# Four-input weight sum of each folded gate and up projection made by GpSimd's two-input addition instead of VectorE's

## The diff under test

The sum leaves VectorE's program in all three sets of a network and goes into GpSimd's, with the same operands and the same signal; GpSimd waits for the LOWER quarter to have landed, for the sum of three, and for the split of LOWER. In GpSimd's program the three sums of a network stand behind the scale of the norm ahead of that network. In the first network of each layer of the second stack they stand ahead of the loads of the attention's small weights, which waited for unit 28 of 42 before.

```diff
+            def four_sum(f, k):
+
+                pool.wait_ge(fold_landed[LOWER], 16 * (fold_index(f, k) + 1))
+                pool.wait_ge(fold_made[THREE_SUM], fold_index(f, k) + 1)
+                pool.wait_ge(lo_ready, ffns[f][0] + FOLD_AT[k][1] + 1)
+                pool.tensor_tensor(fold_raw[LOWER][:, :], fold_raw[LEFT][:, :], fold_raw[LOWER][:, :], ALU.add)\
+                    .then_inc(fold_made[FOUR_SUM], 1)
+
+            def four_sums(f):
+                for k in range(FOLDS):
+                    four_sum(f, k)
...
                 norm(3 + 4 * l)
+                four_sums(l)
                 norm_halves(4 + 4 * l)
...
                 norm(9 + 3 * l)
 
+                four_sums(2 + 2 * l)
                 pool.wait_ge(unit_used, ffns[2 + 2 * l][0] + UP_AT[8] + 1)
...
                 norm(11 + 3 * l)
+                four_sums(3 + 2 * l)
...
-                def four_sum(k):
-
-                    landed(k, LOWER)
-                    dve.wait_ge(fold_made[THREE_SUM], fold_index(f, k) + 1)
-                    dve.wait_ge(lo_ready, u0 + FOLD_AT[k][1] + 1)
-                    dve.tensor_tensor(fold_raw[LOWER][:, :], fold_raw[LEFT][:, :], fold_raw[LOWER][:, :], ALU.add)\
-                       .then_inc(fold_made[FOUR_SUM], 1)
...
                 split_lo(u0 + FOLD_AT[0][3])
-                four_sum(0)
                 split_lo(u0 + FOLD_AT[0][4])
...
                 split_lo(u0 + FOLD_AT[1][3])
-                four_sum(1)
                 hidden_rest(5)
...
                 first_gate(2)
-                four_sum(2)
                 split_lo(u0 + FOLD_AT[2][4])
```

## The program it belongs to

```python
# first stack
gu = h @ w_gate_up[i]
f = (jax.nn.silu(gu[..., :D_FF]) * gu[..., D_FF:]) @ w_down[i]
...
# second stack, twice in each layer
def swiglu(x, wg, wu, wd):
    return (jax.nn.silu(x @ wg) * (x @ wu)) @ wd
```

## The kernel as it stood

| what | before |
|---|---|
| median of 3 runs | 1568.18 us (1566.9 to 1568.26) |
| profiled execution, its span | 1566.42 us, 1564.6 us |
| TensorE busy | 1543.8 us (99%) |
| VectorE busy | 1330.9 us (85%) |
| ScalarE busy | 989.4 us (63%) |
| GpSimd busy | 93.4 us (6%) |
| the 18 sums of the change on VectorE (L1837) | 41.1 us, 2282 ns each |
| TensorE's granted clock, mean | 0.999 |
| waits of TensorE that the profile names, twelve kinds added up | 12.7 us |

### Its profile

One profiled execution on the slowest core, in us unless ns is written; L12 is line 12 of the kernel. 1 busy time (PEld: TensorE's weight loads), 2 busy tenths in 40 slices (PEclk: granted clock), 3 DMA queues, 4 the chain that ended last, 5 costly groups with the idle time before them and its releaser, 6 DMA issues.

```text
span 1564.6 us, 21205 instructions
## 1 busy us (share of the span) xinstructions
PE 1543.8 (99%) x8276; PEld 1278.9 (82%) x8276; DVE 1330.9 (85%) x1438; ACT 989.4 (63%) x1382; POOL 93.4 (6%) x184
## 2 busy tenths in 40 slices
PE   9999999999999999999999999999999999999998
PEld 7778888877888888888877888888888887788886
DVE  6869999787999989999658599998999766789997
ACT  7756666675666666666558466665655656666565
POOL 1000000040000000020030000000002003000000
PEclk9999999999999999999999999999999999999999
DMA  8326663624765356575440365637458352074551
GB/s 296 132 81 242 242 215 100 199 81 134 255 222 185 132 177 239 190 255 168 169 135 2 112 241 213 228 119 258 156 207 261 121 186 82 2 254 156 211 214 54
DMA packets 150771, 270.84 MB, mean 173 GB/s; under 512 B 4968, under 2 KB 73824, under 8 KB 150672
## 3 DMA queue, kind: packets, MB, share of 16 engines
q1 hardware_dynamic: 147696, 261.87, 48.8%
q0 software_dynamic: 2544, 7.09, 1.7%
q10 hardware_dynamic: 432, 0.53, 0.1%
HBM read 268.42 MB, written 1.05 MB: 172 GB/s over the span
## 4 chain that ended last, share of the span: by engine, by line
PE 93%; DVE 4%; ACT 2%; issue 1%; DMA 0%; POOL 0%; SPq 0%; POOLq 0%; DVEq 0%; ACTq 0%
PE pair L2778 13%; PE bank L2654 8%; PE bank L2655 8%; PE bank L2656 8%; PE pair L2867 7%; PE pair L2868 7%; PE pair L2871 7%; PE pair L2782 7%; PE bank L2748 6%; PE bank L2721 3%; PE pair L3135 2%; PE bank L3186 1%; PE bank L3156 1%; PE pair L2654 1%; PE pair L2922 1%; PE pair L2655 1%
## 5 line engine op out<-in xcount | busy, mean ns | idle before, releaser
L1646 DVE TENSOR_TENSOR w_lo<-raw,w_hi 128x2048 fp32r<-128x2048 f32 (+2 forms) x185 | 419.3, 2275 | 58.5 <-ACT w_hi L1013 57.3
L1013 ACT ACTIVATE w_hi<-raw 128x2048 fp32r<-128x2048 f32 (+2 forms) x189 | 358.7, 1904 | 100.8 <-PE bank L2656 46.8
L1013 ACT ACTIVATE w_hi<-fold_raw 128x2048 fp32r<-128x2048 f32 x108 | 206.9, 1916 | 72.8 <-PE pair L2782 32.9
L1646 DVE TENSOR_TENSOR w_lo<-fold_raw,w_hi 128x2048 fp32r<-128x2048 f32 x108 | 245.7, 2283 | 1.6 <-ACT w_hi L1013 1.1
L2778 PE MATMUL pair<-xt,w_hi 128*128 128x512 f32 x912 | 221.7, 394 | 0.1
L2654 PE MATMUL bank<-w_hi,hid_hi 128*128 128x512 f32 x528 | 206.5, 391 | 0.0
L2655 PE MATMUL bank<-w_hi,hid_lo 128*128 128x512 f32 x528 | 205.7, 390 | 0.0
L2656 PE MATMUL bank<-w_lo,hid_hi 128*128 128x512 f32 x528 | 205.6, 389 | 0.0
L2778 PEld LDWEIGHTS pair<-xt,w_hi 128*128 128x128 f32 x912 | 167.7, 188 | 33.3 <-issue 0.5
L2782 PEld LDWEIGHTS pair<-xt,w_lo 128*128 128x128 f32 x912 | 118.1, 191 | 5.2
L2782 PE MATMUL pair<-xt,w_lo 128*128 128x256 f32 x912 | 119.7, 283 | 0.0
(11 more groups left out here) (355 smaller groups left out, 2572.3 us busy)
## 6 DMA issues: line engine op xcount, KB each, us to landing
raw<-in_ffn_wd SPq DMA_DIRECT2D x44, 1024.0 KB, 5.2
fold_raw<-in_w_gate_up SPq DMA_DIRECT2D x24, 1024.0 KB, 9.1
fold_raw<-in_ffn_wg SPq DMA_DIRECT2D x24, 1024.0 KB, 9.1
fold_raw<-in_ffn_wu SPq DMA_DIRECT2D x24, 1024.0 KB, 7.4
raw<-in_w_down SPq DMA_DIRECT2D x22, 1024.0 KB, 5.0
raw<-in_w_in SPq DMA_DIRECT2D x21, 1024.0 KB, 5.2
raw<-in_w_gate_up SPq DMA_DIRECT2D x20, 1024.0 KB, 5.1
raw<-in_ffn_wg SPq DMA_DIRECT2D x20, 1024.0 KB, 5.4
```

Source lines behind the costliest of these rows:

```text
L1013: act.activation(w_hi[u % RING][:, 0:filled(u)], raw_of(u)[:, 0:filled(u)], ACT.Copy)\
L1646: dve.tensor_tensor(w_lo[s][:, 0:filled(u)], raw_of(u)[:, 0:filled(u)], w_hi[s][:, 0:filled(u)].bitcast(F32), ALU.subtract)\
```

## Timing with the edit

Slower: a run takes 4.2% more time than it did.

The kernel became slower: 1634.2 us median (1628.45 to 1634.96, 4 runs) against 1568.16 us before, a ratio of 1.0415 (95% interval 1.0391 to 1.0439). That is 66 us more, 3.7 us for each of the 18 moved sums.

A forecast was written before the change was run, and what follows sets the result against it. The prediction took TensorE to bound the kernel where the change acts, busy 1543.8 us of a 1564.6 us span. From 1568.2 us it took off about 0.7 for small gaps: 1567.5 us, within 1564 to 1571 us.

The forecast's parts named there:

- No gain from relieving VectorE: Feed-forward networks: taking 18 sums of 2.28 us, 41 us, from VectorE gains only 0 to 2 us from small gaps.
- The sum is slower on GpSimd but in time: Sum of 2048 columns on GpSimd: 4.9 to 11.4 us, ending before ScalarE rounds it, 14.2 us after LOWER's split.
- Later loads of the small attention weights do no harm: Loads of the small attention weights: some 25 us later, still ahead of the attention.
- VectorE isn't held up by GpSimd: VectorE beside GpSimd's additions: not visibly held up, as a split in the attention took 2.29 us beside them.
- TensorE names no wait on these splits, so VectorE doesn't hold it: Feed-forward networks: no TensorE wait on whole-unit splits or weight sums, so VectorE, though 85% busy, doesn't hold TensorE back.
- The strongest rival: GpSimd ahead only once VectorE runs dry: seventh unit 1.3 us late, 18 times, 23 us; slower by over 0.2%: chance 0.14.

## Looking back

### Why the prediction was wrong

The main cause: while GpSimd adds two tiles in SBUF, VectorE can't run an operation with both inputs in SBUF. Each of the 18 sums held one VectorE operation of 2.28 us up: twelve times the split (the making of a unit's low part) of the down product's weights, which TensorE needed next and which lasted 5.64 to 5.76 us; in the first set of each network another split (6.10 us) or another sum (6.71 to 6.73 us). With only 32 of the 2048 columns added on GpSimd, everything else as changed, the kernel took 1567.7 us and no split lasted over 2.30 us; with the whole sum it took 1634.2 us.

- *No gain from relieving VectorE.* Right. The forecast was 0 to 2 us; with the sum gone from VectorE and almost nothing on GpSimd the ratio to before was 1.0001 (0.9992 to 1.0011).
- *The sum is slower on GpSimd but in time.* Right that it is in time. The estimate was 4.9 to 11.4 us for one sum; it lasted 4.6 us undisturbed, just under that, and 8.70 us at most, and in the first set of the first network it was done 7.9 us before ScalarE took it. Made to start one split later, it made the kernel faster (1593.1 us), not slower.
- *Later loads of the small attention weights do no harm.* Right: with only 32 columns added they came 13 us later than before (709.6 against 696.1; the forecast said some 25), and that kernel lost nothing.
- *VectorE isn't held up by GpSimd.* This step failed, and with it the prediction. It rested on one VectorE split of 2.29 us that ran beside a group of GpSimd additions before the change. The price was paid on the other side, and the trace of before shows it when the eight additions are taken one by one (minimum/median/maximum ns; then the addition beside the split, with the one behind it):

```profile
L869 POOL TENSOR_TENSOR blk<-kcv_t,pe_t x8: 448/453/2605, 806.7 to 811.8; 64x120 f32<-64x120 f32 x8
...
808.43 3.01 POOL L869 TENSOR_TENSOR blk<-kcv_t,pe_t 64x120 f32<-64x120 f32 x2
```

  One addition of 0.45 us lasted 2.61 us. It is recorded as starting at 808.43, like the split, and ended 0.31 us after the split did (811.03 against 810.72). The two engines excluded each other already; there it was GpSimd that waited. The mean of a group, in which waiting counts as work, doesn't show that.
- *TensorE names no wait on these splits, so VectorE doesn't hold it.* The waits were as read, but no wait isn't room. Before the change the second set's down split ended at 200.98 + 2.29 = 203.27 and the first matmul that needs it began at 204.21: 0.94 us in hand. Held up by 5.76 - 2.29 = 3.47 us it comes 2.5 us late; the measured wait is 2.42 us. The two rows of before:

```profile
200.98 2.29 DVE L1646 TENSOR_TENSOR w_lo<-raw,w_hi 128x2048 fp32r<-128x2048 f32 x1 [0.58 <-ACT w_hi L1013]
...
204.21 0.39 PE L2654 MATMUL bank<-w_hi,hid_hi 128*128 128x512 f32 x1
```

  Moving the sum behind that one split took the 28.4 us of such waits away and brought 41 us back, though VectorE was held up as long.
- *The strongest rival, 1591 us: GpSimd gets ahead only once VectorE runs dry, and the sum comes too late.* It had the two engines in each other's way, but with GpSimd as the one that waits, and only a late sum as its harm. GpSimd did wait in the first sets, yet the sum was in time; the harm came from VectorE's waiting. The rival also had no term for the matmuls after a pause: the granted clock fell to 0.57 of full speed behind a stall of 2.42 us, and stretches of this kind, behind nine of the twelve long stalls, cost 16 us over the span.

The shorter waits of the first set (up to 1.1 us each) left the clock alone: in the first network it is 1.00 from 166.8 to 178.0, across all three of them, and the kernel with the sum one split later keeps such waits at a mean clock of 0.999.

### What to carry to other kernels

Before work moves from VectorE to GpSimd, look at what VectorE runs beside it: if VectorE's operations have both inputs in SBUF, they don't overlap with GpSimd's sums, nor, in the one run that tried it, with its one-input copies; one of the two waits until the other's instruction is over. Measure the room of the consumer as the gap from the end of an operation to the start of what needs it, not as the absence of a wait. If the move is wanted nevertheless, short pieces and a start behind the urgent operation limit the harm (1578.2 and 1593.1 us against 1634.2), but here nothing was to be gained.

### What the runs showed that was not expected

- A GpSimd sum that was ready while VectorE ran two two-input operations back to back waited for both in three of the six networks (8.70 us instead of 4.6) and for one of them in the other three (6.55 to 6.61 us). A sum of only 32 columns, 0.25 us by itself, took up to 4.35 us there. What decides is open.
- A GpSimd copy of 128 x 2048 floats takes 1.91 us, less than VectorE's 2.28 us for a sum of that size and less than half of GpSimd's own 4.6 us for two inputs.
- A pause of 2.3 to 2.4 us at TensorE cost up to 1.8 us more afterwards, but not always: behind nine of twelve such pauses the next 24 matmuls took 7.03 to 7.21 us instead of 5.44, behind the other three, at a granted clock of 1.00, 5.57 to 5.59.
